# Layer 0: one group of 16 gathered U rows handled in the output stage, three residual sums in the expert stage

## What was changed

- The output stage of layer 0 gathers the 16 U rows of group 0 as soon as its experts are known (`Lead.gather`, a ring of six buffers), and takes their dots in turn with the routing of group 1.
- In that stage the residual sums of tiles 3, 4 and 0 are left out; ScalarE copies the four later products out of PSUM (`keep`). The expert stage does those three sums in periods 0 to 2, one in each, between its dots.
- The order in the output stage is another: both halves of the output weights are loaded first, three tiles' heads are normalized before the first residual sum, and routing 0 stands before the last tile's heads.
- Until the three sums are done (48 V rows), the V ring of layer 0 has five buffers; later it has nine, and in layer 1 nine as well.
- In both layers the residual stream is scaled by ScalarE and no longer by VectorE. The layer norm's rows stay in their own buffer.

```diff
+    def gather(self, pool, u):
+        n = len(self.ring)
+        for r in range(TOPK):
+            if r >= n:
+                pool.wait_ge(self.used_u, r + 1 - n)
...
+    def dot(self, dve, passed, r):
...
+        dve.scalar_tensor_tensor(out=self.ring[r % n], in0=self.ring[r % n], scalar=1.0, in1=self.xm_ps, op0=ALU.mult,
+                                 op1=ALU.mult, accum_out=self.small.act_u[0][:, r:r + 1]).then_inc(self.used_u, 1)
...
+def lead_rows(m):
+    return [row_of(m.big, 5), row_of(m.big, 8), row_of(m.big, 14), row_of(m.wrk, 13), row_of(m.big, 10), row_of(m.big, 11)]
...
             head_norm(0)
             head_norm(1)
-            residual(0)
+            head_norm(2)
...
+            layer_norm(dve, m, rest, rest_act, 0, z, m.X[:, 1, :], "added", passed)
             dve.wait_ge(rest.sem, rest.at(0, "done"))
             front.prepare(dve)
-            head_norm(2)
-            residual(1)
             head_norm(3)
-            residual(2)
+            for k in range(14):
+                front.route_piece(dve, passed, 0, k)
             head_norm(4)
-            front.routes(dve, passed)
-            residual(3)
-            residual(4)
+            pieces = route_one()
+            for r in range(TOPK):
+                lead.dot(dve, passed, r)
+                next(pieces, None)
+            dve.wait_ge(kept, 1)
+            for _ in residual_steps(dve, m, rest, rest_act, 1, 2, product_row(m, 2), passed):
+                pass
...
+    v_early = [row_of(m.big, 12), row_of(m.big, 13), row_of(m.big, 14), row_of(m.big, 5), row_of(m.wrk, 13)]
+    v_more = [m.mod[:, n, c, :] for n in range(2) for c in range(2)]
+    V_OPENS = len(late) * TOPK if late else len(v_early)
+    ring_v = Ring(v_early, v_more, V_OPENS, (N - 1) * TOPK + on_pe(N - 1))
...
+            if lead:
+                routed(1)
+                for r in range(len(v_early)):
+                    row_v(0, r)
+                    row_u(1, r)
+                for r in range(len(v_early), RU):
+                    row_u(1, r)
+                for r in range(len(v_early), TOPK):
+                    row_v(0, r)
+                    if r + RU - len(v_early) < TOPK:
+                        row_u(1, r + RU - len(v_early))
...
             def period(i):
                 now = period_routes[i]
                 gelu_argument(i)
+                if late and i == 0:
+                    gelu_weight(i)
+                    steps = [late_steps(0)] + [route_steps(R) for R in now]
+                else:
...
+                    if late and i < len(late):
+                        steps.append(late_steps(i))
+                steps = chain.from_iterable(steps)
                 for r in range(TOPK):
                     if i + 1 < N:
                         dot(i + 1, r)
...
+                    for _ in range(max(len(now), 2 if late and i < len(late) else 0)):
+                        next(steps, None)
```

More of the change, by code:

```diff
@@ L806, with layer_norm_steps @@
 NORM = "st0 st1 mv eps rstd centred gained"
-def layer_norm(nc, dve, m, order, act_order, i, y, out, ready, passed, rows=None):
+def layer_norm_steps(dve, m, order, act_order, i, y, out, ready, passed):
     stats, mv, rs = m.stat[:, 0:12], m.stat[:, 12:14], m.stat[:, 14:15]
     own = lambda step: dve.wait_ge(order.sem, order.at(i, step))
-    rows = m.lnw if rows is None else rows
+    rows = m.lnw
     if ready is not None:
@@ L826, in layer_norm, with residual_steps @@
     dve.tensor_scalar(y, y, mv[:, 0:1], rs, ALU.subtract, ALU.mult).then_inc(order.sem, 1)
+    yield
     own("centred")
     dve.tensor_tensor(y, y, rows[:, 0, :], ALU.mult).then_inc(order.sem, 1)
+    yield
     own("gained")
     dve.tensor_tensor(out, y, rows[:, 1, :], ALU.add).then_inc(order.sem, 1)
+    yield
+def layer_norm(dve, m, order, act_order, i, y, out, ready, passed):
+    for _ in layer_norm_steps(dve, m, order, act_order, i, y, out, ready, passed):
+        pass
+def residual_steps(dve, m, rest, rest_act, k, t, z, passed):
+    dve.tensor_tensor(z, z, m.mod[:, 2, min(t, 1), :], ALU.mult).then_inc(rest.sem, 1)
+    yield
+    dve.wait_ge(rest.sem, rest.at(k, "scaled"))
+    dve.scalar_tensor_tensor(out=z, in0=m.X[:, t, :], scalar=ALPHA, in1=z, op0=ALU.mult, op1=ALU.add)\
+        .then_inc(rest.sem, 1)
+    yield
+    yield from layer_norm_steps(dve, m, rest, rest_act, k, z, m.X[:, t, :], "added", passed)
 def layer_norm_sqrt(act, m, order, act_order, i):
@@ L835, in layer_norm_sqrt, with __init__, show, product_row @@
     act.activation(m.stat[:, 14:15], m.stat[:, 14:15], ACT.Sqrt).then_inc(act_order.sem, 1)
-def mixer_output(nc, m, a):
+class Lead:
+    def __init__(self, nc, m, carried, ring):
+        self.m, self.ring, self.small = m, ring, PeerSmall(m)
+        self.landed = [carried.sem(f"landed{r}") for r in range(len(ring))]
+        self.used_u, self.shown = carried.sem("used_u"), carried.sem("shown")
+        self.gather_passed = carried.sem("gather_passed")
+        self.xm_ps = m.ps[:, 4:6, :].rearrange("p b n -> p (b n)")
+    def gather(self, pool, u):
[3 more added lines that the diff above has]
+                pool.wait_ge(self.used_u, r + 1 - n)
+            pool.sem_inc(self.gather_passed, 1)
+            pool.indirect_dma_start(self.ring[r % n], None, u, bass.IndirectOffsetOnAxis(
+                ap=expert_slot(self.m, 0)[:, r:r + 1], axis=0)).then_inc(self.landed[r % n], 16)
+    def show(self, act, scores):
+        act.wait_ge(scores.sem, scores.at(1, "scores"))
+        act.copy(self.xm_ps, modulated_tiles(self.m)[1]).then_inc(self.shown, 1)
+    def dot(self, dve, passed, r):
+        n = len(self.ring)
+        if r == 0:
+            dve.wait_ge(self.shown, 1)
+            dve.sem_inc(passed, 1)
+        dve.wait_ge(self.landed[r % n], (r // n + 1) * 16)
+        dve.scalar_tensor_tensor(out=self.ring[r % n], in0=self.ring[r % n], scalar=1.0, in1=self.xm_ps, op0=ALU.mult,
+                                 op1=ALU.mult, accum_out=self.small.act_u[0][:, r:r + 1]).then_inc(self.used_u, 1)
+def lead_rows(m):
+    return [row_of(m.big, 5), row_of(m.big, 8), row_of(m.big, 14), row_of(m.wrk, 13), row_of(m.big, 10), row_of(m.big, 11)]
+def product_row(m, t):
+    return row_of(m.wrk, 8 + t)
+def mixer_output(nc, m, a, lead):
     layer, N = 0, NT
@@ L869, in _ @@
                 sp.dma_start(nw[:, h * s:(h + 1) * s], norm_w.partition_broadcast(P)).then_inc(norm_loaded, 16)
-            sp.dma_start(W[:, :, 0:HALF], w[:, :, 0:HALF]).then_inc(w_loaded[0], 16)
+            for n in range(2):
+                sp.dma_start(W[:, :, n * HALF:(n + 1) * HALF], w[:, :, n * HALF:(n + 1) * HALF]).then_inc(w_loaded[n], 16)
             load_rows(sp, m, a, layer, 0, (2,), "mix", loaded)
-            sp.dma_start(W[:, :, HALF:D], w[:, :, HALF:D]).then_inc(w_loaded[1], 16)
             front.load(sp, a)
             front.loaded(sp)
+        @block.gpsimd
+        def _(pool):
+            pool.wait_ge(head.sem, head.at(3, "gated"))
+            pool.sem_inc(lead.gather_passed, 1)
+            pool.wait_ge(front.route.sem, front.route.at(0, "expert"))
+            lead.gather(pool, u)
         @block.tensor
@@ L882, in turn, with output @@
                 for c in range(KD):
-                    tr = pe.transpose(m.ps[:, c // 4, (c % 4) * P:(c % 4 + 1) * P], m.y[:, c * P:(c + 1) * P], m.ident)
+                    tr = pe.transpose(m.ps[:, c // 4, (c % 4) * P:(c % 4 + 1) * P], y[k % 2][:, c * P:(c + 1) * P],
+                                      m.ident)
                 tr.then_inc(transposed, 1)
-            def output(k, n):
+            def output(k, n, part=range(KD)):
                 if n == 0:
                     pe.wait_ge(copied, k + 1)
-                    if k >= 2:
-                        pe.wait_ge(rest.sem, rest.at(k - 2, "scaled"))
+                    if k == 2:
+                        pe.wait_ge(rest.sem, rest.at(0, "scaled"))
+                    if k > 2:
+                        pe.wait_ge(kept, k - 2)
                 if k == 0:
                     pe.wait_ge(w_loaded[n], 16)
-                for c in range(KD):
+                for c in part:
                     mm = pe.matmul(m.ps[:, out_bank[k % 2] + n, :], turned[k % 2][:, c, :], W[:, c, n * HALF:(n + 1) * HALF],
                                    start=c == 0, stop=c == KD - 1)
-                if n == 1:
+                if n == 1 and part[-1] == KD - 1:
                     mm.then_inc(product, 1)
@@ L900, in _ @@
             output(0, 0)
+            output(0, 1)
             turn(1)
-            output(0, 1)
             output(1, 0)
+            front.transpose(pe)
             turn(2)
-            output(1, 1)
-            front.transpose(pe)
+            front.queries(pe)
+            output(1, 1, range(KD // 2))
+            front.scores(pe)
+            output(1, 1, range(KD // 2, KD))
             output(2, 0)
-            front.queries(pe)
             turn(3)
             output(2, 1)
-            front.scores(pe)
```

(162 more changed lines are left out.)

166 lines of the change are left out of this document (85 added, 81 removed).

## What the kernel has to compute

```python
xp = layer_norm(DEEPNORM_ALPHA * xp + mp[2] * yp, ln_mix_g[l], ln_mix_b[l])
xs = layer_norm(DEEPNORM_ALPHA * xs + ms[2] * ys, ln_mix_g[l], ln_mix_b[l])
...
qh = _f32(xt @ w_q).reshape(PEER_TBLOCK, PEER_HEADS, 2, PEER_HALF)
s = jnp.einsum('thpd,hpnd->thpn', qh, _f32(subkeys))
...
act = jax.nn.gelu(_f32(jnp.einsum('td,ted->te', xt, u_tab[eidx])))
return jnp.einsum('te,ted->td', (gate * act).astype(xt.dtype), v_tab[eidx])
```

## Where the time went without the edit

| what | before |
|---|---|
| time, median of 3 | 4410.88 us (4409.98 to 4413.34) |
| span of the profiled execution | 4409.3 us |
| busy: PE, DVE, POOL, ACT | 80%, 69%, 57%, 17% |
| bytes moved by the DMA engines | 1491.65 MB, of them 1342.34 by the gathers' queue |
| last residual sum of layer 0's output stage ends | 633.71 us from the span's start |
| first gather of layer 0's expert stage issued | 635.48 us |
| first dot product of that stage | 645.18 us |
| first sum of a V row on TensorE | 673.57 us |

### One profiled run, no edit

The page is one execution under the profiler, slowest core; times in us unless marked ns, Lnnn a source line. Parts: engine busy times, 40 slices in busy tenths (PEclk is TensorE's granted clock), DMA queues, the critical chain, the costliest instruction groups (busy, mean ns, idle before and its releaser), DMA issues. The chain is left out here.

```text
span 4409.3 us, 41525 instructions
## 1 busy us (share of the span) xinstructions
PE 3529.3 (80%) x11702; PEld 1756.0 (40%) x11702; DVE 3058.1 (69%) x7280; ACT 746.8 (17%) x2088; POOL 2512.6 (57%) x2589
## 2 busy tenths in 40 slices
PE   5987768888888888877977675888888888788876
PEld 3456544334333434422445343333343333333332
DVE  2754578777777777776779467766676766676776
ACT  0011111111111111211024131111111111111221
POOL 0000017767677777776755103777777777777775
PEclk8988889999999999999987787999999999999999
DMA  6731329999999999999987634999999999999998
GB/s 241 252 133 19 110 83 403 405 407 407 398 404 405 399 406 404 401 404 381 371 331 246 209 115 184 408 407 405 405 404 405 401 406 405 401 404 405 402 409 345
DMA packets 453089, 1491.65 MB, mean 338 GB/s; under 512 B 49860, under 2 KB 71236, under 8 KB 452612
## 3 DMA queue, kind: packets, MB, share of 16 engines
q0 software_dynamic: 368640, 1342.34, 77.3%
q1 hardware_dynamic: 80068, 138.34, 9.3%
q10 hardware_dynamic: 4160, 8.39, 0.6%
HBM read 1484.07 MB, written 4.82 MB: 338 GB/s over the span
## 5 line engine op out<-in xcount | busy, mean ns | idle before, releaser
L1629 DVE SCALAR_TENSOR_TENSOR wrk<-wrk,ps 128x1024 f32<-128x1024 f32 x1184 | 1439.9, 1218 | 801.8 <-DMA wrk<-in_peer_u,route_gate 801.2
L1567 POOL DMA_INDIRECT wrk<-in_peer_u,route_gate x1184 | 1124.8, 950 | 729.9 <-issue 458.3
L1431 PE MATMUL ps<-mod,diag 128*128 128x512 f32 x1152 | 568.4, 618 | 153.5 <-DMA mod<-in_peer_v,route_gate 153.2
L1576 POOL DMA_INDIRECT mod<-in_peer_v,route_gate x584 | 567.7, 972 | 178.5 <-issue 158.8
L1431 PE MATMUL ps<-mod,y 128*128 128x512 f32 x1184 | 530.3, 597 | 16.8 <-DMA mod<-in_peer_v,route_gate 16.8
L1431 PE MATMUL ps<-lnw,y 128*128 128x512 f32 x592 | 343.6, 735 | 223.7 <-ACT y L1505 222.7
L1431 PEld LDWEIGHTS ps<-mod,diag 128*128 128x128 f32 x1152 | 197.6, 189 | 516.4 <-DMA mod<-in_peer_v,route_gate 369.2
L1576 POOL DMA_INDIRECT lnw<-in_peer_v,route_gate x292 | 278.1, 952 | 210.9 <-DVE route_gate L1156 121.9
L1431 PE MATMUL ps<-big,diag 128*128 128x512 f32 x576 | 285.5, 618 | 100.5 <-DMA big<-in_peer_v,route_gate 100.5
L1431 PEld LDWEIGHTS ps<-mod,y 128*128 128x128 f32 x1184 | 217.8, 191 | 279.8 <-issue 222.2
L1576 POOL DMA_INDIRECT big<-in_peer_v,route_gate x292 | 276.1, 946 | 89.1 <-issue 73.2
(11 more groups left out here) (517 smaller groups left out, 4291.7 us busy)
## 6 DMA issues: line engine op xcount, KB each, us to landing
wrk<-in_gla_w_in SPq DMA_DIRECT2D x12, 2048.0 KB, 13.1
wrk<-in_peer_u,route_gate POOLq DMA_INDIRECT x1184, 9.3
big<-in_peer_w_q SPq DMA_DIRECT2D x16, 1024.0 KB, 16.7
mod<-modulation_rows SPq DMA_DIRECT2D x22, 512.0 KB, 6.6
lnw<-in_ada_w SPq DMA_DIRECT2D x14, 768.0 KB, 6.0
mod<-in_ada_w SPq DMA_DIRECT2D x40, 256.0 KB, 3.2
qk<-in_ada_w SPq DMA_DIRECT2D x13, 768.0 KB
mod<-in_ada_w SPq DMA_DIRECT2D x13, 768.0 KB, 6.1
```

The costliest lines, as they stand in the source:

```text
L1431: mm = pe.matmul(m.ps[:, b + h, :], diag[r], ring_v[r % RV][:, h * HALF:(h + 1) * HALF], start=r == 0 and i % 2 == 0, stop=r == on_pe(i) - ...
L1567: pool.indirect_dma_start(ring_u[r % RU], None, u, bass.IndirectOffsetOnAxis(ap=expert_slot(m, slot_at[work[i]])[:, r:r + 1], axis=0)).the ...
L1576: pool.indirect_dma_start(ring_v[r % RV], None, v, bass.IndirectOffsetOnAxis(ap=expert_slot(m, slot_at[work[i]])[:, r:r + 1], axis=0)).the ...
L1629: dve.scalar_tensor_tensor(out=ring_u[r % RU], in0=ring_u[r % RU], scalar=1.0, in1=xm_ps, op0=ALU.mult, op1=ALU.mult, accum_out=act_u[i % ...
```

## A guess before measuring

The prediction took layer 0's expert stage as bound by the DMA engines and the output stage by VectorE and its waits; 21 + 22 - 13 + 3 = 33 us less gave 4378 us, range 4360 to 4396.

## Measured

The edit saved 0.93% of the run time.

| | before | after |
|---|---|---|
| time, median | 4410.43 us (4408.67 to 4413.34) | 4370.76 us (4365.39 to 4373.06) |
| span of the profiled execution | 4409.3 us | 4367.9 us |
| VectorE begins the output stage | 505.25 us | 501.43 us |
| VectorE ends the output stage | 633.71 us | 605.63 us |
| first gather of the expert stage issued | 635.48 us | 607.37 us |

The kernel is 39.7 us faster by the medians; the ratio of the times is estimated at 0.9907 (0.9893 to 0.9921). The traced execution of after reached the output stage 3.8 us early, in code that the change doesn't touch; six traces of this study reached it between 501.4 and 505.3 us.

A forecast was written before the change was run, and what follows sets the result against it.

The forecast's parts named there:

- 16 x 1.30 = 21 us less: Expert stage of layer 0: 16 rows leave the DMA-bound stream for idle DMA time, at 1.30 us a row.
- The output stage ends 22 us earlier: Output stage of layer 0: VectorE's list, laid out with the change, ends near 612 us instead of 634.
- a wait of 10: Output stage: VectorE should lose a wait such as the 10 us for the product.
- a wait for the scores: Output stage: VectorE gains a wait of perhaps 8 us, since routing 0 now stands early.
- the earlier weights and the first product save more: Output stage: a further saving on VectorE's list, given no size of its own.
- A worse start, 3 us: Expert stage's start: about 3 us lost, where diagonals, queries and the layer norm's root queue on ScalarE.
- the 7 us that the prediction gave for filling before: Expert stage's start in the kernel before: filling cost only some 7 us.
- 10 us for the three periods: Expert stage, periods 0 to 2: with five V buffers, query products or waits for ScalarE drain the queue; 10 us lost.
- Some 3 us in layer 1: Layer 1: the scaling on ScalarE and the ninth V buffer may give some 3 us.

## Afterwards

### Why the prediction was right, and which terms were not

Forecast were 4378 us (4360 to 4396), a sum of -33 us: 21 for early rows and 22 for a shorter output stage, less 13 for the expert stage's start and first three periods, and 3 in layer 1. Measured were 4370.76 us, -39.7. The direction, the two main terms and the range held.

**The main cause.** The kernel became faster because two pieces of work moved to where their engine had time. Sixteen gathered rows left a stretch in which the DMA engines are the limit, at 403 GB/s or 1.30 us a row, and were fetched in the output stage, where they had been busy for 26% of the time: 20.8 us. Three residual sums of 8.25 us left the output stage, in which VectorE sets the end, for periods in which it has slack: 24.8 us, less about 5 us that the first periods lose. Each was shown by taking it away. With the sums put back and the early rows kept the kernel took 4391.6 us, 21.2 less than the kernel before, timed beside it at 4412.85; with the rows put back and the sums deferred it took 4390.5 us. Each part taken away cost 17 to 21 us of the 39.7. Both runs keep the output stage's new order, in which the 16 dots of 1.2 us find their time; that order was not run by itself.

**"16 x 1.30 = 21 us less": right.** With the sums put back and the early rows kept, the stretch from the output stage's start to the first gather behind it was as long as before (130.7 against 130.2 us), and the gain was those rows.

**"The output stage ends 22 us earlier": right in size (24.3 us), with its largest saving left without a number and the dots misread.** The prediction took three sums (25 us) and a wait of 10 off VectorE's list, put 16 dots (19) and a wait for the scores (8) on it, and left the 14 us that are missing to 22 without a number ("the earlier weights and the first product save more"). With the sums put back the way to the first gather was 24.8 us longer, and the wait for the scores was 7.4: both right. VectorE's waits for TensorE's products fell by 26.3 us, from 32.8 to 6.5, where 10 were named. The new order, with ScalarE's copies of the products, did that and not the deferral: with the sums put back they were 6.3. And the 19 us of dots are VectorE's time, not the kernel's: without them the stage's end came only 4.9 us earlier, because TensorE's products end 98 us after the stage's start with or without the dots, and VectorE then sat idle for 9.5 us until the last product was copied. The same slip, dots counted at full price in this stage, led the theory written down ahead of the run without early rows to expect them to be worth 2 to 8 us; taking them away cost 17 to 20.

**"A worse start, 3 us": wrong.** Before, the 32nd gathered row had landed 51.4 us after the expert stage's first issue, in which 36 rows' worth were moved (four were vectors read first): 36 x 1.30 leaves 4.6 us lost. After, with 16 rows fetched ahead, the 16 rows up to the 32nd took 25.4 us, again 4.6 lost (the 7 us that the prediction gave for filling before were 4.6 as well). ScalarE's queue did hold VectorE up, by 6.0 us at the first weights, but GpSimd's issues ran on meanwhile, one every 1.24 us.

**"10 us for the three periods": the size by luck, the cause mostly wrong.** The lead, by which a gathered row lands earlier than before, shrank by 10.3 us between the 32nd and the 128th row, about as forecast. But 5.2 of these are four rows' worth of gate and norm vectors, which before were read at the stage's very start: a shift, not a price. So the real charge of start and periods was about 5 us where 13 were forecast, and this is the term that was most mis-sized. The prediction blamed five V buffers, drained by query products and waits for ScalarE. In the stretch of the three periods GpSimd waited only some 2 us beyond the 0.30 us gap in front of every issue, which bounds what a lack of V buffers can have done to it; kept for six more periods, five buffers cost 4.9 us, under 1 us a period. Waits for ScalarE were not tried by themselves.

What the runs show in their place is GpSimd. It issues a gather every 1.24 us, close to the 1.30 us that the DMA engines need for a row, and an issue took up to 2.00 us instead of 0.94 when it met one of the deferred operations that read two operands from SBUF. With one of those operands read from PSUM, in a kernel whose values are other values, the issues over 1.2 us went from 14 to 5 (before there were six or seven) and 3.7 of the 5.1 us came back in the trace; its time, 4368.98 us, is not clear of the changed kernel's. The Trainium skill has a rule near this on the page "SBUF — State Buffer", section "Who interferes with whom": a VectorE instruction with two SBUF inputs contends with a GpSimd instruction that reads SBUF, and not with one that only writes it. The trace agrees if an issue counts as one that reads, with 1.97 to 2.00 us beside such operations and 0.94 beside the dots. The same section infers that the making of a DMA's descriptors needs the writing side, by which a tensor_tensor would leave an issue alone; the issues here were longer, and the measurement decides. The profile does list route_gate, the row numbers in SBUF, among an issue's operands; that this read is what waits no run here shows.

**"Some 3 us in layer 1": not seen.** The lead was 42.4 us at the end of layer 0's expert stage and 42.6 at the last row. The ninth buffer and the scaling on ScalarE brought nothing that can be seen there, nor in the traces of the four other kernels that have them: three lost 0.5 to 1.6 us in layer 1, and one 11. No run took either away.

**The sum.** 20.8 + 24.3 - 5 = 40 us, against 39.7 measured. That they agree so closely is in part luck: counted from the output stage's start the two traces differ by 40 us at the 128th row and by 37.6 at the end, and the changed kernel's trace reached that start 3.8 us earlier in code that is the same. The forecast missed 7 us because it charged 8 us too much for the start and the first periods, saw 2 us too little in the output stage, and counted 3 us in layer 1 that were not seen.

What stays open: 1.4 us of the 5.1 us of lost throughput, which reading PSUM did not bring back, and whether VectorE's load, ScalarE or the five buffers took them; and what each part of the output stage's new order is worth.

### What to carry to other kernels

Where one stage leaves the DMA engines mostly idle and the next is bound by them, a row fetched early is worth most of its transfer time (17 to 20 of 20.8 us for 16 rows here), as long as the work on it mostly fits into waits that another engine sets anyway; so look for which engine ends the stage after VectorE's list has been shortened. VectorE work moved beside a stream of gathers can have a price that VectorE's slack doesn't show: where GpSimd's issue rate is as close to the DMA engines' rate as here (1.24 against 1.30 us a row), count the operations with two SBUF operands. Before charging a loss of throughput to a mechanism, subtract the bytes that merely moved into that stretch.

### What the runs showed of the hardware that was not expected

A gather's issue on GpSimd, 0.94 us with 0.30 us between two, took 1.97 to 2.00 us beside a 128 x 1024 float32 operation of VectorE with two SBUF operands, and 1.40 to 1.45 us beside the 128 x 512 ones of the routing. With one of the operands in PSUM most of these long issues were gone, 14 against 5. Six executions traced reached the same point of unchanged code at times between 501.4 and 505.3 us, so a difference of 4 us between two traces need not belong to the change.
